# Products of constants in TensorE's rests between the last routing products and the first expert's

### Which function is being tuned?

```python
def hier_moe(h, w_group, w_router, w_gate, w_up, w_down):
    ...
    group_probs = jax.nn.softmax((xt @ w_group).astype(jnp.float32), axis=-1)
    gp, gi = lax.top_k(group_probs, 1)                      # 1 group of 4
    ...
    ev, ei = lax.top_k(elog, EXPERT_TOPK)                   # 2 of its 8 experts
    ...
    for g in range(N_GROUPS):
        a = jnp.einsum('nd,edf->nef', xt, w_gate[sl])       # 1024 -> 256
        b = jnp.einsum('nd,edf->nef', xt, w_up[sl])
        hh = jax.nn.silu(a) * b * comb[:, sl, None]
        y = y + jnp.einsum('nef,efd->nd', hh, w_down[sl])   # 256 -> 1024
```

### What does the change do?

Fifteen matmuls are added, each of the identity with 256 columns of the constants (the identity and a triangle), into bank 2 of PSUM. Nothing reads what they write. They signal no semaphore and wait for none of their own; they stand in TensorE's program between waits that were there before. Bank 2 is later started afresh by the sample's sum (`ys_sum`).

```diff
+            def keep_busy(count):
+
+                for _ in range(count):
+                    nc.tensor.matmul(bank[2][:, 0:256], ident, cst[:, 0:256], start=True, stop=True)
+
...
             routed(NT - 1, 1)
+            keep_busy(4)
             places(NT - 1)
+            keep_busy(2)
             entries(NT - 1, 0, 1)
             nc.tensor.matmul(bank[6][:, NE * NT:NE * (NT + 1)], nones, earlier[:, NT, :], start=True, stop=True,
                              skip_group_check=True).then_inc(pos_ready, 1)
+            keep_busy(2)
             entries(NT - 1, 1, 3)
+            keep_busy(6)
...
             pe.wait_ge(gath[0], 16)
             x_to_width(0, xgp_ready)
+            keep_busy(1)
             for n in range(NE):
                 pe.wait_ge(xgT_ready, n + 1)
```

### What did one profiled run look like?

The page is one execution under the profiler, slowest core; times in us unless marked ns, Lnnn a source line. Parts: engine busy times, 40 slices in busy tenths (PEclk is TensorE's granted clock), DMA queues, the critical chain, the costliest instruction groups (busy, mean ns, idle before and its releaser), DMA issues.

```text
span 877.7 us, 11753 instructions
## 1 busy us (share of the span) xinstructions
PE 822.8 (94%) x4541; PEld 501.5 (57%) x4541; DVE 319.7 (36%) x917; ACT 233.7 (27%) x482; POOL 184.4 (21%) x225
## 2 busy tenths in 40 slices
PE   5999999999999999899999999999599999999875
PEld 3465344488665666576676677455455555555452
DVE  4222564999554442132232336435621111111000
ACT  3021233011234333233333351212112222222211
POOL 3214440000132321300000001100123433434222
PEclk9999999999999999999999999999789999999998
DMA  8622220223300200020304049844779999999995
GB/s 281 169 97 72 58 96 1 81 69 132 113 1 1 96 1 1 26 79 1 144 1 97 1 166 414 327 162 147 275 255 395 393 400 400 397 393 398 400 406 152
DMA packets 59544, 155.76 MB, mean 177 GB/s; under 512 B 15385, under 2 KB 22009, under 8 KB 52321
## 3 DMA queue, kind: packets, MB, share of 16 engines
q1 hardware_dynamic: 50912, 141.74, 43.2%
q0 software_dynamic: 8576, 13.28, 5.6%
HBM read 147.10 MB, written 15.99 MB: 186 GB/s over the span
## 4 chain that ended last, share of the span: by engine, by line
PE 80%; DMA 5%; SPq 3%; DVE 3%; POOL 3%; ACT 2%; issue 2%; POOLq 0%; DVEq 0%; ACTq 0%
PE quad L860 18%; PE pair L1191 9%; PE quad L1326 6%; PE quad L1437 6%; PE pair L1437 5%; PE pair L1054 5%; PE quad L928 4%; DMA arena<-in_w_up 3%; PE pair L1450 3%; PE quad L1450 3%; PE pair L850 2%; PE quad L1148 2%; SPq L726 2%; POOL arena L1915 2%; PE pair L975 1%
## 5 line engine op out<-in xcount | busy, mean ns | idle before, releaser
L860 PE MATMUL quad<-ring_w,xnT 128*128 128x512 f32 (+1 forms) x192 | 79.3, 553 | 0.0
L1054 PE MATMUL pair<-xnT,ring_w 128*128 128x272 f32 x256 | 68.9, 404 | 0.9 <-POOLq L1921 0.9
L1191 PE MATMUL pair<-xnT,ring_w 128*128 128x272 f32 x256 | 65.8, 403 | 0.0
L1979 POOL DMA_INDIRECT out_y_prompt<-ring_w,idx x32 | 50.8, 1587 | 65.4 <-ACT ring_w L1792 63.5
L860 PE MATMUL quad<-xnT,ring_w 128*128 128x280 f32 (+1 forms) x256 | 60.6, 396 | 0.0
L2221 DVE CUSTOM_DVE_ANT_0 arena<-quad,arena 128x528 f32<-128x528 f32 (+4 forms) x34 | 17.7, 520 | 103.9 <-PE quad L1246 60.9
L1191 PEld LDWEIGHTS pair<-xnT,ring_w 128*128 128x128 f32 x256 | 46.5, 189 | 15.3 <-issue 6.9
L1054 PEld LDWEIGHTS pair<-xnT,ring_w 128*128 128x128 f32 x256 | 45.7, 190 | 16.4 <-issue 7.9
L860 PEld LDWEIGHTS quad<-xnT,ring_w 128*128 128x128 f32 x256 | 48.2, 190 | 11.3 <-issue 0.8
L1974 POOL DMA_INDIRECT ring_w<-xn_d,idx x32 | 33.3, 1040 | 98.6 <-PE quad L1428 46.8
L860 PEld LDWEIGHTS quad<-ring_w,xnT 128*128 128x128 f32 x192 | 34.3, 189 | 31.7 <-issue 26.1
(11 more groups left out here) (284 smaller groups left out, 1246.4 us busy)
## 6 DMA issues: line engine op xcount, KB each, us to landing
arena<-in_w_gate SPq DMA_DIRECT2D x21, 1024.0 KB, 22.6
arena<-in_w_up SPq DMA_DIRECT2D x21, 1024.0 KB, 24.9
arena<-in_w_down SPq DMA_DIRECT2D x40, 512.0 KB, 20.4
ring_w<-in_w_in SPq DMA_DIRECT2D x8, 2048.0 KB, 8.6
ring_w<-in_w_down SPq DMA_DIRECT2D x20, 512.0 KB, 21.9
xnT<-in_w_gate SPq DMA_DIRECT2D x4, 1024.0 KB, 19.4
xnT<-in_w_up SPq DMA_DIRECT2D x4, 1024.0 KB, 21.5
ring_w<-in_w_in SPq DMA_DIRECT2D x3, 1024.0 KB, 9.3
```

What stands on the lines that cost most here:

```text
L860: last = nc.tensor.matmul(o, l, r, start=i == 0, stop=i == len(mms) - 1)
L1054: last = nc.tensor.matmul(bank[6 + job % 2][:, 0:hi - lo], chunk8(6 + cb // 4)[:, k, c0:c0 + P], xT[:, k, lo:hi], start=k == 0, stop=k == ...
L1191: last = nc.tensor.matmul(bank[6 + job % 2][:, 0:hi - lo], w[:, k, c0:c0 + P], rhs[:, k, lo:hi], start=k == 0, stop=k == kt - 1)
L1979: pool.indirect_dma_start(yp_half, bass.IndirectOffsetOnAxis(ap=rows, axis=0), Yb[:, q, :], None, bounds_check=2 * SEQ - 1, oob_is_err=Fal ...
```

### What were the times without the change?

| what | value |
|---|---|
| time, median of 3 (lowest to highest) | 881.73 us (881.31 to 883.99) |
| profiled execution: time, span | 879.46 us, 877.7 us |
| TensorE busy; DMA over the span | 94%; 186 GB/s of HBM reads |
| DMA busy share, 660 to 800 us and 800 to 840 us | 1.02 to 1.05, and 1.03 |
| TensorE busy, 660 to 800 us and 800 to 840 us | all of it, and 34.70 of 40 us |
| TensorE idle ahead of the last `places`; ahead of `entries` for v = 0; ahead of `entries` for v = 1, 2; ahead of `x_to_width(0)`; ahead of the first `gate_up` | 2.47; 1.20; 1.56; 3.92; 0.75 us |
| last `places` at the lower clock; the tile before's at the higher | 0.64 + 0.61 us; 0.30 + 0.39 us |
| `entries` for v = 0 at the lower clock; a whole `entries` (96 columns) at the higher | 1.06 us; 0.58 us |
| output products, 128x512, eight in a row at the higher clock | 3.60 us |
| TensorE's last products; clock falls | 869.4 us; about 873 us |

### What happened to the run time?

New time over old: 0.9966, so close to no change.

| | median | range | executions |
|---|---|---|---|
| before, beside the change | 880.53 us | 877.50 to 883.99 | 20 |
| the change | 877.83 us | 874.86 to 881.73 | 20 |

The ratio is 0.9966 with an interval of 0.9955 to 0.9977: 3.0 us less, 2.0 to 4.0. The three executions of before that were known ahead (median 881.73 us) are among the 20, whose median is 1.2 us lower. The profiled execution of the change took 877.99 us with a span of 876.2 us.

A forecast was written before the change was run, and what follows sets the result against it. Latency bounds TensorE from last routing products to first expert (VectorE, then gather); DMA is saturated from the eighth expert's load. Gains of 1.92, 0.39 and about 0.5 sum to 2.8 us; with clock doubt, 879.1 us, 877.9 to 881.6 in 8 of 10.

The forecast's parts named there:

- Clock falls in the stretch, and slow gate and up: Between last routing products and first expert: TensorE's clock halves, returning inside first gate and up, 5.59 us against second's 3.67 us.
- The sum of 2.8 us if the clock holds: Gain at the first expert: 1.92 us on gate and up, 0.39 us on turning, about 0.5 us on first entries.
- They fit into the rests even at half clock: Added products, 0.23 us each at full clock, 0.45 us at half, fit TensorE's rests (first four begin full), delaying nothing.
- If the clock falls there, gate and up stay slow, 0.5 to 1.3 us gained: Clock falling in about 3 us of rest behind the six products, before the gather lands: about 880.7 us.
- The gain reaches the end through the weights: Eighth expert's load waits for half of first gate and up; DMA, then saturated, starts its stream about 2.7 us earlier.
- The slower end: Clock falls early, half-speed fillers overrun rests, hold entries back about 1 us, gates still slow: 882.7 us; slower by over 0.3%: 0.04.

### Why was the prediction right in its main mechanism and missed its range?

**The main cause.** The change is 3.0 us faster (ratio 0.9966, 0.9955 to 0.9977) because TensorE's granted clock is at 2.4 GHz when the first expert's gate and up products begin: they take 3.67 us in place of 5.59 us. They free half of a weight slot earlier, and the stream of expert weights, at rest until then, restarts about 2.2 us earlier. With the fifteen products narrowed from 256 columns to 16 the clock fell as before, gate and up took 5.54 us and the ratio was 1.0000 (0.9987 to 1.0013).

**Clock falls in the stretch, and slow gate and up: right.** The forecast read from the windows and from two experts' gate and up that 1.92 us were lost to the clock. The change got back 5.59 - 3.67 = 1.92 us.

The Trainium skill, TensorE: Matmul & The Clock Gate, section "What's actually happening", says that the slow clock is the default and that activity releases it. The trace agrees: in the change it came back within 634 to 636 us, while the six products ran, ahead of the turning of the gathered rows.

**The sum of 2.8 us if the clock holds: right in size.** In the profiled executions, counted from the last routing product, the first gate and up ended 2.41 us earlier in the change (18.95 against 21.36 us), and 2.70 us earlier in an execution in which the clock didn't fall anywhere in this stretch (18.66 us). Measured were 3.0 us, 2.0 to 4.0. The terms: 1.92 us on gate and up; 0.50 us on the turning (1.13 to 0.63 us), forecast 0.39 us; 0.43 us on the entries that the gather waits for (1.06 to 0.63 us), forecast about 0.5 us. That last term did not reach the turning in the profiled execution of the change: the gather was sent 0.42 us earlier but took 0.2 us longer (6.0 against 5.80 us), and the rest went to the overrun that follows.

**"They fit into the rests even at half clock": wrong.** The duration of one added product was mis-sized. Eight recorded 512-column matmuls in 3.60 us were read as eight products of 0.45 us; they are four of 0.90 us, for each product is recorded as two matmuls. So one of 256 columns takes 0.49 us at the full clock (four in 1.97 us) and not 0.23 us, and about twice that at half (two took 1.11 us at the full clock and 2.05 us at half). Those two in 2.05 us stood where the rest before had been 1.56 us, which cost next to nothing: the entries behind them began 8.49 us behind the last routing product, and 8.45 us in an execution in which TensorE was done with the two and waited for them. Six took 4.71 us, partly at half clock, where the rest had been 3.92 us; the gather landed at about 636.0 us and the turning began at 636.25 us, so they held it back by under 0.3 us. With four in place of six the turning began 0.39 us earlier (13.50 against 13.89 us from the last routing product), but the ratio, 0.9970 (0.9957 to 0.9984), can't be told from that of the change beside it, 0.9964 (0.9951 to 0.9976).

**"If the clock falls there, gate and up stay slow, 0.5 to 1.3 us gained": wrong, and this made the forecast too cautious.** In the profiled execution of the change the clock did fall, within 628 to 630 us, and the six long products brought it back before the gather landed; that execution still ended gate and up 2.41 us earlier. The kernel with only the seven last products shows it alone: the clock fell as before, within 624 to 626 us, was back within 634 to 636 us, and gate and up took 3.68 us. Its ratio was 0.9986 (0.9975 to 0.9998). With only the eight first ones the clock was down when the gather landed, gate and up took 6.03 us, and the ratio was 0.9998 (0.9984 to 1.0012). The mis-sized duration is part of the same step. The forecast saw about 3 us of rest behind the six products; its own figures give 2.5 us at the full clock (3.92 less six times 0.23) and 1.2 us at half. At the length that they have, they left none.

**The gain reaches the end through the weights: right, as far as the runs tell.** The forecast took DMA's standstill ahead of the eighth expert's load for the link, and had the stream start 2.7 us earlier; it started 2.2 us earlier. From its start to the gate and up of the last expert but one it took 211.67 us before and 210.98 us in the change, so that gate and up began 2.9 us earlier, counted from the last routing product. With that load made to wait for all of the first gate and up, and all fifteen products kept, the gain fell to 1.3 us (ratio 0.9985, 0.9973 to 0.9997), although the mean granted clock of its executions was 0.992, as high as with the change (0.991), and the first gate and up ended as early as in any profile. What carries the 1.3 us that stay is not separated: in that kernel too the first pair of half loads starts 0.79 us earlier than before (18.70 against 19.49 us from the last routing product) and the second pair 1.85 us earlier (19.55 against 21.40 us), so the stream may carry them as well.

**The slower end: did not come.** The forecast gave 4 in 100 to fillers that overrun and hold back the entries for the gather. The two products ahead of those entries took 1.11 us, and the gather was sent 0.42 us earlier than before, counted from the last routing product (7.62 against 8.04 us).

**The number.** Forecast were 879.1 us and 877.9 to 881.6 us, measured 877.83 us, 0.07 us below. The step that failed for the absolute time is the start of the sum: it went from 881.73 us, the median of three executions, and 20 executions of the same kernel have 880.53 us; less the forecast gain that would be 877.9 us. As a difference the forecast was 2.6 us (881.73 less 879.1); the two medians differ by 2.70 us and the ratio says 3.0 us. The other failed step, the doubt about a clock that falls during the gather, pulled the likeliest gain 0.2 us below the sum and the chance of a gain over 0.3% down to 0.49; the bottom of the range left room for less than 4 us of gain.

### What carries over to other kernels?

Where TensorE waits on a latency chain and then starts the work that everything hangs on, look at the granted clock at that start, and price the loss from two equal groups of products on either side of the clock's return. Products of 16 columns as fillers brought nothing here, those of 256 did. The fillers that weighed most were those in the wait for the gather: without them and the one behind the turning no gain showed, and with these seven alone it was 1.2 us. They need not fill it to the end: with four for six a rest of 2.62 us stayed and the ratio was 0.9970 beside 0.9964. Price fillers from recorded durations per product of the program, since an overrun delays the very work that they are to speed up. Follow the gain to what stands still meanwhile: with the clock won back and the next load held up, 1.3 us of the 3.0 us were left.

### What did the runs show of the hardware that was not expected?

The clock fell in the change within 628 to 630 us although no rest of TensorE since the last routing product had been longer than 0.69 us, and did not fall in an execution of the kernel with four products for six, which has a rest of 2.62 us. The window in that rest (busy us of PE, PEld, DVE, ACT and POOL, then the clock):

```profile
636.00:638.00 2.00, 0.00 (x0) 0.00 (x0) 1.79 (x7) 0.00 (x0) 0.00 (x0) 1.00 1.03 408
```

The products on TensorE don't settle it alone: in both profiled executions of the change the clock fell, and in that of the kernel whose eighth load waits longer, with the same products on TensorE, it stayed up. Over the 20 executions of the change the mean granted clock goes from 0.987 to 0.995.

The Trainium skill, TensorE: Matmul & The Clock Gate, section "What's actually happening", says that the monitoring runs freely and doesn't start with the kernel, so that the point of the return varies between runs. Two profiled executions of the change agree: they reached the last routing product at 622.36 and 622.28 us, and the mean granted clock of 634 to 636 us was 0.61 in the one and 0.73 in the other, so it came back earlier in the second.

With the added products 16 columns wide TensorE shows 1.70 us busy of 2 within 622 to 624 us, more than the 1.64 us of the change, and its clock fell within the next 2 us while that of the change held.

```profile
622.00:624.00 2.00, 1.70 (x16) 1.60 (x15) 0.96 (x6) 0.30 (x2) 0.85 (x2) 1.00 1.02 387
```

Later in the profile of the change the clock was down once more for a short time. TensorE, being ahead, waited for weights, and one gate and up took 5.36 us:

```profile
816.32 5.36 PE L1446 MATMUL quad<-xnT,ring_w 128*64 128x256 f32 x32 [1.85 <-DMA xnT<-in_w_up]
```

The next experts again wait for their weights (1.05 us ahead of the gate and up at 832.92 us, 2.18 us ahead of those at 842.01 us), so that loss was within slack that DMA sets.

A single execution says little about a change of this size. The profiled one of the kernel with four products had one of the best stretches of all (18.67 us to the end of gate and up) and took 882.98 us, 5.0 us more than that of the change: it had reached the last routing product at 625.00 us, 2.6 us later, and in the last expert TensorE had a rest of 1.70 us, behind which the profile shows nothing that it waited for, and one of 0.90 us where the change has 0.38 us. Its twelve executions have a median of 877.99 us.
